# The eps term of a head norm: added on GpSimd to the squares, or by a second averaging matmul

**Profile.** One profiled execution on the slowest core, in us unless ns is written; L12 is line 12 of the kernel. 1 busy time (PEld: TensorE's weight loads), 2 busy tenths in 40 slices (PEclk: granted clock), 3 DMA queues, 4 the chain that ended last, 5 costly groups with the idle time before them and its releaser, 6 DMA issues.

```text
span 4275.6 us, 71933 instructions; the slowest of 8 cores (4251.6 to 4275.6 us)
## 1 busy us (share of the span) xinstructions
PE 4053.1 (95%) x25356; PEld 1764.1 (41%) x25356; DVE 2452.6 (57%) x4023; ACT 2639.0 (62%) x3697; POOL 722.1 (17%) x663
## 2 busy tenths in 40 slices
PE   6996899999999998999999999999899999999999
PEld 3442344444444443444444444444344444444444
DVE  3675565564654586646556465468664655646552
ACT  4568776665766476657666576547565766657630
POOL 0573300000000372000000000037200000000000
PEclk9987999999999999999999999999899999999999
DMA  9669996635436424353353533532435335353353
GB/s 240 128 130 167 158 204 152 204 125 178 145 119 200 145 97 151 113 206 129 123 205 118 184 144 118 203 137 97 155 119 205 129 129 190 118 206 123 118 186 135
DMA packets 183660, 655.15 MB, mean 153 GB/s; under 512 B 13984, under 2 KB 84896, under 8 KB 137632
## 3 DMA queue, kind: packets, MB, share of 16 engines
q1 hardware_dynamic: 129456, 566.67, 38.9%
q0 software_dynamic: 53872, 83.89, 10.3%
HBM read 602.27 MB, written 115.34 MB: 168 GB/s over the span
## 4 chain that ended last, share of the span: by engine, by line
PE 83%; DVE 7%; ACT 5%; DMA 2%; issue 2%; POOL 1%; SPq 0%; DVEq 0%; ACTq 0%; POOLq 0%
PE pall L1051 16%; PE pall L1039 14%; PE pall L930 9%; PE pall L963 8%; PE pall L974 7%; PE pall L858 6%; PE pall L910 6%; PE pall L941 4%; PE pall L985 4%; ACT sb_ov L1134 2%; PE pall L1005 2%; PE pall L996 2%; PE pall L1028 1%; DVE sb_ov L1313 1%; DVE sb_ov L1317 1%
## 5 line engine op out<-in xcount | busy, mean ns | idle before, releaser
L1134 ACT ACTIVATE sb_ov<-pall 128x1024 bf16<-128x1024 f32 x1536 | 1505.1, 1020 | 651.5 <-PE pall L930 639.3
L1051 PE MATMUL pall<-sb_ov 128*128 128x512 bf16 x3072 | 724.1, 380 | 0.0
L1039 PE MATMUL pall<-sb_ov 128*128 128x512 bf16 x2688 | 635.6, 380 | 5.6 <-DVE sb_ov L1359 5.6
L1313 DVE TENSOR_TENSOR sb_ov<-sb_ov 128x1024 bf16<-128x1024 bf16 x768 | 499.1, 691 | 164.1 <-ACT sb_ov L1155 164.1
L930 PE MATMUL pall<-sb_ov 64*128 64x512 bf16 x3072 | 498.8, 391 | 50.6 <-ACT sb_ov L1134 44.4
L1317 DVE TENSOR_TENSOR sb_ov<-sb_ov 128x1024 bf16<-128x1024 bf16 x768 | 494.2, 684 | 0.0
L1401 POOL TENSOR_TENSOR sb_ov<-sb_ov 128x512 bf16<-128x512 f32 x96 | 100.0, 1041 | 2197.4 <-DVE sb_ov L1322 2197.4
L1051 PEld LDWEIGHTS pall<-sb_ov 128*128 128x128 bf16 x3072 | 287.0, 98 | 391.4 <-issue 67.8
L963 PE MATMUL pall<-sb_ov 128*128 128x512 bf16 x1536 | 409.0, 390 | 0.2
L1039 PEld LDWEIGHTS pall<-sb_ov 128*128 128x128 bf16 x2688 | 250.4, 98 | 345.8 <-issue 65.0
L910 PE MATMUL pall<-sb_ov 128*128 128x512 bf16 x1536 | 382.9, 395 | 0.0
(11 more groups left out here) (124 smaller groups left out, 4593.4 us busy)
## 6 DMA issues: line engine op xcount, KB each, us to landing
sb_ov<-wb_up SPq DMA_DIRECT2D x96, 1024.0 KB, 4.9
sb_ov<-wb_down SPq DMA_DIRECT2D x96, 1024.0 KB, 5.3
sb_ov<-k_s SPq DMA_DIRECT2D x96, 512.0 KB, 5.4
sb_ov<-wb_g SPq DMA_DIRECT2D x48, 1024.0 KB, 6.5
sb_ov<-v_s SPq DMA_DIRECT2D x96, 512.0 KB, 4.6
sb_ov<-x SPq DMA_DIRECT2D x48, 512.0 KB, 7.0
sb_ov<-wb_at SPq DMA_DIRECT2D x24, 1024.0 KB, 5.0
sb_ov<-x POOLq DMA_DIRECT2D x12, 2048.0 KB, 11.4
```

The costliest lines, as they stand in the source:

```text
L1039: r = pe.matmul(bank(b), lhsT=ovb(wlo + k * 512 + (f % 4) * 128, 128), rhs=hT(O_H2T)[:, :, k, :], start=k == 0, stop=k == 7)
L1051: r = pe.matmul(bank(b), lhsT=ovb(O_UT + f * 512 + tt * 128, 128), rhs=ovb(wlo + f8 * 512, 512), start=f == 0, stop=f == 31)
L1134: act.activation(out=ovb(lo, 2048).rearrange("p (m u c) -> p m u c", m=2, u=2)[:, :, u, :], in_=pall[:, b:b + 2, :], func=AF.Exp, scale=0. ...
L1313: v.tensor_tensor(out=two, in0=two, in1=ovb(O_C, 512).unsqueeze(1).to_broadcast([128, 2, 512]), op=ALU.mult).then_inc(S["comb1"], 1)
```

**Starting point.**

| quantity | value |
|---|---|
| time, median of 2 runs | 4279.17 us (4278.88 to 4279.45) |
| profiled execution | 4277.15 us, span 4275.6 us |
| spans of the 8 cores | 4251.6 to 4275.6 us |
| busy TensorE (matmul), VectorE, ScalarE, GpSimd | 95%, 57%, 62%, 17% |
| chain that ended last | TensorE 83%, VectorE 7%, ScalarE 5%, DMA 2%, issue 2%, GpSimd 1% |

**Computes.**

```python
def rmsnorm(x, g):
    xf = x.astype(jnp.float32)
    y = xf * lax.rsqrt(jnp.mean(xf * xf, axis=-1, keepdims=True) + EPS)
    return (y * g.astype(jnp.float32)).astype(x.dtype)

# diff_attention, for each block of queries
s = jnp.einsum('bhqd,bhkd->bhqk', qblk, k) * scale
p = jax.nn.softmax(s, axis=-1).reshape(B, N_HEADS, 2, Q_BLOCK, S)
a = p[:, :, 0] - lam * p[:, :, 1]
return jnp.einsum('bhqk,bhkd->bhqd', a.astype(v.dtype), v)

# encoder_layer
o = diff_attention(q, k, v, lam)                   # (B, H, S, 2Dh)
o = rmsnorm(o, g_sub) * (1.0 - lambda_init)        # per-head norm over 128 features
attn_out = o.transpose(0, 2, 1, 3).reshape(B, S, V_WIDTH) @ w_attn_br
```

**Change tried.** The step `oex`, which spread the eps term over a [128 x 512] tile, is gone, and so is the matmul that added this tile to the mean. In its place the step `oep` stands behind `osq` in the list: four GpSimd additions, one for each query quarter, add the eps term in place to the squares on the 32 partitions and 128 columns that belong to the quarter. The factor 4 in `lneps` makes up for the average over 128 partitions, of which 32 carry the term.

```diff
-            at(b + D["ceps"], lambda H=H: (put("ceps", H), put("oex", H)))
+            at(b + D["ceps"], lambda H=H: (put("ceps", H)))
...
-            at(last + D["ob"], lambda H=H: (put("ob", H), put("osq", H)))
+            at(last + D["ob"], lambda H=H: (put("ob", H), put("osq", H), put("oep", H)))
             at(last + D["ms"], lambda H=H: put("ms", H))
...
                     take(B_S, "mln", H)
-                    pe.wait_ge(*after("oex", H))
-                    pe.matmul(bank(B_S), lhsT=ones, rhs=ovb(O_EX[H % 2], 512), start=True, stop=False)
-                    pe.matmul(bank(B_S), lhsT=onesm, rhs=ovb(O_SQ, 512), start=False, stop=True)._wait_ge(*after("osq", H)).then_inc(S["ms"], 1)
+                    pe.matmul(bank(B_S), lhsT=onesm, rhs=ovb(O_SQ, 512), start=True, stop=True)._wait_ge(*after("oep", H)).then_inc(S["ms"], 1)
...
                     if H > 1:
-                        act.wait_ge(*after("oex", H - 2))
+                        act.wait_ge(*after("oep", H - 2))
...
-                    v.memset(lneps, math.log(EPS)).then_inc(S["set_lneps"], 1)
+                    v.memset(lneps, math.log(4.0 * EPS)).then_inc(S["set_lneps"], 1)
...
-                elif kind == "oex":
+                elif kind == "oep":
                     H, = key
-                    if H > 1:
-                        pool.wait_ge(*after("ms", H - 2))
-                    pool.tensor_tensor(out=ovb(O_EX[H % 2], 512).rearrange("p (q c) -> p q c", q=4), in0=ovf(O_EE[H % 2], 256).unsqueeze(1).to_broadcast([128, 4, 128]),
-                                       in1=quad.unsqueeze(2).to_broadcast([128, 4, 128]), op=ALU.mult)._wait_ge(*after("ceps", H)).then_inc(S["oex"], 1)
+                    pool.wait_ge(*after("ceps", H))
+                    pool.wait_ge(*after("osq", H))
+                    for q in range(4):
+                        rows, cols = slice(32 * q, 32 * q + 32), slice(O_SQ + 128 * q, O_SQ + 128 * q + 128)
+                        r = pool.tensor_tensor(out=ov[rows, cols], in0=ov[rows, cols], in1=ov[rows, O_EE[H % 2]:O_EE[H % 2] + 256].bitcast(F32), op=ALU.add)
+                    r.then_inc(S["oep"], 1)
```

More of the change, by code:

```diff
@@ L39 @@
 O_OT = (75264, 79360)
-O_L, O_D, O_CE, O_EE, O_CX, O_EX, O_C = 83456, 83968, 84224, (84480, 84736), 84992, (85504, 86016), 86528
+O_L, O_D, O_CE, O_EE, O_CX, O_C = 83456, 83968, 84224, (84480, 84736), 84992, 86528
 NRING = 4
```

**Outcome.** New time over old: 1.0049, so close to no change.

The kernel became slightly slower: the ratio of its time to that of the kernel before is 1.0049, with a 95% interval from 1.0035 to 1.0063. That is 21 us more (4279 x 0.0049), about 4300 us. The prediction was 4267 us, between 4253 and 4292 us. The profiled execution took 4302.25 us, with core spans from 4272.3 to 4300.7 us. Ratios here are taken over runs in which neither half of the chip was held at a lower clock throughout.

A forecast was written before the change was run, and what follows sets the result against it. The prediction took TensorE to bound the kernel where the change acts. From 4279 us it subtracted 21 us for removed matmuls and added 9 us for waits at tight heads: 4267 us, between 4253 and 4292 us.

The forecast's parts named there:

- a matmul is worth the 0.22 us between two starts, not its 0.39 us: TensorE, head norms: matmuls overlap, so each removed averaging matmul saves 0.22 us; 96 of them save 21 us, not 37 us.
- in the usual head the additions just fit: Usual head: 3.0 us between the squares' end and the averaging holds four GpSimd additions of about 2.3 us.
- estimate of 0.57 us: GpSimd: one 128-column addition, put on the line through a 512-column square (1.04 us) and a 256-column addition (0.73 us).
- one head of eight is tight and waits 1.5 us: One head in eight has 0.86 us of room, so TensorE waits about 1.5 us; twelve such heads cost up to 18 us.
- estimate of 2.3 us for four additions: GpSimd, behind the squares of each head norm: four 128-column additions of about 0.57 us take about 2.3 us.
- the halving: Twelve tight heads: of up to 18 us of TensorE waits, half, 9 us, was taken as delaying the end.
- strongest way to the other side: Additions of 0.8 us each: 84 usual heads wait 0.2 us, 12 tight ones 2.3 us; 45 us added, giving 4303 us.

**Why the prediction was wrong.**

The main cause of the 21 us of loss: in the seventh head of eleven of the twelve groups TensorE stands still for 2.1 us, 23 us in all, until the fourth GpSimd addition is done, and in 5 of the 11 (core 0; 41 of 88 on all cores) the clock falls behind the wait, which costs 1.7 us more each, 8.5 us. The saved matmuls give back about 15 us. With that one averaging placed two slots later in these groups, the changed kernel took 0.9960 of the time of the kernel before (0.9936 to 0.9983), a gain of 17 us; the kernel before with the same move took 0.9994 of it (0.9979 to 1.0009).

1. The step "a matmul is worth the 0.22 us between two starts, not its 0.39 us" was right as a price: from the second head's averaging to the sixth's, each later group is 0.9 us shorter, 0.22 us a head. The total, 96 of them and 21 us, was too high. In the first group TensorE waits 40 times for ScalarE's exponentials, 23.0 us on core 0, and nothing clear was gained (0.4 us shorter on core 0, -1.2 to +2.4 us on cores 1, 3, 5, 6 and 7). In the other eleven the matmuls of the first two heads give nothing clear either, on core 0: from the first averaging to the second is 0.1 us longer than before, from the eighth to the next group's first 0.3 us longer in all eleven together. The measured value of all is about 15 us, the distance between the two kernels with the averaging moved. That is 0.17 us for each of 88 matmuls; at 0.39 us it would have been 34 us.

2. The step "in the usual head the additions just fit" was right. Four additions took 1.86 us, one every 0.48 us, against an estimate of 0.57 us from a 256-column and a 512-column instruction, and in the later groups TensorE waited at no usual head.

3. The step "one head of eight is tight and waits 1.5 us" named the right head and was too small, 1.5 us against 2.1 us. The estimate of 2.3 us for four additions was compared with 0.86 us of room, but there the additions took 2.93 us, because VectorE runs the combinations of the eighth head beside them. With VectorE made to wait until the additions were through, they took 1.85 us, the wait fell from 2.09 to 1.02 us (so without VectorE the estimate would have been too large), and the kernel took 1.0014 times the time before in place of 1.0049. The sign stood in the trace before the change: at this head in the third group GpSimd's squares ended at 1024.72 and its spread of the eps term ran on to 1025.72, VectorE started a pair of combinations beside it at 1025.13, and the pair took 1.75 us, where usual pairs take 1.29 us. The Trainium skill, page "SBUF — State Buffer", section "Who interferes with whom", says that a VectorE instruction with two inputs in SBUF contends with a GpSimd instruction that reads SBUF. The trace agrees that both slow down. The Trainium skill speaks there of an exclusive lock too; the measurement shows less than that, since the additions (1.86 us alone) and four combinations (2.58 us alone) were both through in 3.5 us, from 1024.33 to 1027.81, and not in 4.4 us.

4. The step that failed outright is the halving: the prediction put the tight heads' waits at 18 us and took only 9 us of it as delaying the end. TensorE runs gate matmuls there, 16 in 3.62 us with no idle time ahead of them, and has no later slack in which to catch up: from the sixth averaging to the seventh is 2.0 us longer than before in every one of the eleven groups, the saved matmul included, and none of it is made good before the end. All 23 us count.

5. The prediction's sum had no term for the clock. Behind the wait of 2.1 us, 16 matmuls took 5.30 us in place of 3.62 us, with a mean granted clock of 0.68 over 5.4 us, in 5 of the 11 groups of core 0 and in none of its groups before the change. With the wait cut to 1.0 us (VectorE held back) or to 0.4 us (the averaging one slot later) it did not occur at any of the 88 seventh heads of the eight cores. The Trainium skill, page "TensorE: Matmul & The Clock Gate", section "What's actually happening", says that the clock passes half or all of its pulses by how busy the engine has been of late. The trace agrees here that there is a lower level of half: behind such a wait weight loads, one for each matmul, start 0.42 us apart, where 16 matmuls in 3.62 us are 0.23 us each. Equal waits of 2.1 us were followed by the low level in 5 of 11 cases only on core 0, and no run was made to find what decides between them.

The sum the other way round: 15 us saved, 23 us of waits and 8.5 us of low clock give +17 us, against a measured +21 us with an interval from +15 to +27 us. Counted from start to start of the matmuls a wait is 2.3 us, 25 us in all, which gives +19 us; core 0 shows +19.4 us. Why the low clock falls on just those groups stays open, since no run steered it.

The prediction's strongest way to the other side gave 4303 us, close to the measured 4300 us, and that was luck: it had additions of 0.8 us everywhere and 17 us of waits at usual heads. Additions took 0.42 us at usual heads, the usual heads of the later groups did not wait, and the 0.8 us stood at the seventh heads alone, where VectorE made it.

**What to carry to other kernels.**

When work is put between a producer and a matmul of an engine that runs in order, look at the room in every place where the pattern occurs, not in the usual one: here 11 of 96 places undid the gain of all the others. In a stage where TensorE has no idle time every wait counts in full, and a wait may cost again by the clock behind it: at 2.1 us it did in 41 of 88 cases, at 1.0 us in none. Price the new instructions with what the other engine does beside them, and move the consumer in those places alone: a move by two slots that was free in the eleven later groups cost 3 to 5 us in the first.

**What the runs showed of the hardware.**

- GpSimd additions of 32 x 128 bf16 and f32 elements took 0.42 us each, 1.86 us for four in a row; beside VectorE's 128 x 1024 bf16 multiplications and additions up to 0.78 us each, 2.93 us for four, and VectorE's took 0.91 us each in place of 0.68 us.
- Waits of 0.57 us ahead of the averaging in seven heads of the first group, where TensorE waits for ScalarE anyway, did not show on core 0: that group was 0.4 us shorter than before the change.
